# Decoder trunk step: x squares, v scalings, closing steps and the last tile in another order

**Profile.** One profiled execution on the slowest core, in us unless ns is written; L12 is line 12 of the kernel. 1 busy time (PEld: TensorE's weight loads), 2 busy tenths in 40 slices (PEclk: granted clock), 3 DMA queues, 4 the chain that ended last, 5 costly groups with the idle time before them and its releaser, 6 DMA issues.

```text
span 358.5 us, 5587 instructions; the slowest of 8 cores (354.5 to 358.5 us)
## 1 busy us (share of the span) xinstructions
PE 295.0 (82%) x1792; PEld 152.0 (42%) x1792; DVE 188.6 (53%) x346; ACT 123.3 (34%) x215; POOL 106.0 (30%) x150
## 2 busy tenths in 40 slices
PE   0322498696999999599999999998999999979840
PEld 0212243242444444244445544444655557756410
DVE  0321133345465453735778755666774566847682
ACT  2511122208452224512354634344615234141120
POOL 5370652111331721221225425113321212212310
PEclk9999999989899999899999999999999999999995
DMA  6999999999999911057015343201261102860222
GB/s 147 203 170 169 167 168 179 219 212 186 167 181 162 193 52 60 30 133 250 2 59 176 96 141 129 71 0 66 112 184 53 31 0 93 231 178 0 80 99 117
DMA packets 13564, 44.50 MB, mean 124 GB/s; under 512 B 1760, under 2 KB 2144, under 8 KB 12384
## 3 DMA queue, kind: packets, MB, share of 16 engines
q0 software_dynamic: 6176, 21.24, 33.2%
q1 hardware_dynamic: 7360, 22.91, 20.4%
HBM read 51.02 MB, written 8.85 MB: 167 GB/s over the span
## 4 chain that ended last, share of the span: by engine, by line
PE 58%; DMA 15%; DVE 9%; issue 6%; ACT 6%; POOL 4%; DVEq 0%; POOLq 0%; ACTq 0%
PE pb L466 33%; DMA wv_bf<-wv_l 13%; PE pb L660 11%; PE pb L563 9%; DMA xa<-x_p 2%; PE pb L392 2%; ACT junk L367 2%; DVE ob L679 2%; POOL win_bf L343 1%; PE pb L713 1%; PE pb L612 1%; DVE ob L676 1%; DVE ob L701 1%; DVE ob L677 1%; ACT hT L408 1%
## 5 line engine op out<-in xcount | busy, mean ns | idle before, releaser
L466 PE MATMUL pb<-hT,win_bf 128*128 128x512 bf16 (+3 forms) x960 | 181.0, 347 | 4.2 <-ACT vn_bf L581 1.7
L466 PEld LDWEIGHTS pb<-hT,win_bf 128*128 128x128 bf16 x960 | 93.7, 99 | 84.8 <-issue 11.1
L660 PE MATMUL pb<-wout_bf,yT 128*128 128x512 bf16 (+1 forms) x272 | 61.5, 379 | 1.0 <-POOL yT L632 1.0
L681 ACT ACTIVATE junk<-ob 128x1024 bf16<-128x1024 f32 (+1 forms) x17 | 18.0, 1056 | 80.1 <-DVE ob L679 60.9
L632 POOL TENSOR_TENSOR yT<-tmp,tmp 128x512 bf16<-128x512 f32 (+3 forms) x20 | 23.4, 1170 | 65.0 <-DVE tmp L622 48.2
L526 POOL TENSOR_TENSOR yT<-tmp,tmp 128x512 bf16<-128x512 f32 (+3 forms) x20 | 22.4, 1119 | 60.5 <-DVE tmp L521 43.3
L660 PEld LDWEIGHTS pb<-wout_bf,yT 128*128 128x128 bf16 (+1 forms) x272 | 25.6, 98 | 30.5 <-issue 1.4
L507 DVE SCALAR_TENSOR_TENSOR tmp<-spad,pv,tmp 128x512 f32<-128x512 f32 (+2 forms) x40 | 26.7, 668 | 21.0 <-ACT tmp L500 13.1
L563 PE MATMUL pb<-wv_bf,hT 128*128 128x512 bf16 (+1 forms) x136 | 32.0, 394 | 2.9 <-DMA wv_bf<-wv_l 2.9
L392 PE MATMUL pb<-ident,xn 128*128 128x128 bf16 (+1 forms) x136 | 11.8, 238 | 24.7 <-DVE xn L378 16.9
L603 DVE TENSOR_TENSOR tmp<-pb,tmp 128x512 f32<-128x512 f32 (+3 forms) x20 | 11.9, 596 | 33.5 <-ACT tmp L602 33.3
(11 more groups left out here) (77 smaller groups left out, 231.7 us busy)
## 6 DMA issues: line engine op xcount, KB each, us to landing
y_p<-ob SPq DMA_DIRECT2D x16, 512.0 KB, 2.7
xc<-x_p SPq DMA_DIRECT2D x14, 512.0 KB, 7.2
wada<-wada_l POOLq DMA_DIRECT2D x6, 1024.0 KB, 30.5
xa<-x_p POOLq DMA_DIRECT2D x10, 512.0 KB, 35.4
win_bf<-win_l POOLq DMA_DIRECT2D x10, 512.0 KB, 40.2
xa<-x_p SPq DMA_DIRECT2D x8, 512.0 KB, 5.8
wout_bf<-wout_l POOLq DMA_DIRECT2D x2, 1024.0 KB, 60.6
win_bf<-win_l POOLq DMA_DIRECT2D x4, 256.0 KB, 25.5
```

What stands on the lines that cost most here:

```text
L466: ii = pe.matmul(bk.t[:, 0:B.N], lhsT=win_bf[:, m, k, :], rhs=hT[B.h][:, k, 0:B.N], start=(k == 0), stop=(k == 7))
L660: ii = pe.matmul(bk.t[R, :], lhsT=yT[B.y][:, k, ti * 128:ti * 128 + P], rhs=wout_bf[:, n, k, :], start=(k == 0), stop=(k == 7))
L681: op("act", lambda e: e.activation(out=junk[R, :], in_=o[R, :], func=AF.Square, accum_out=st[R, 0:1]), r=[ores], w=[sres, "junk"])
```

**Starting point.**

| what | value |
|---|---|
| time, median of 3 runs | 359.27 us (358.94 to 360.8) |
| the profiled execution's own time | 360.02 us |
| its span, slowest core (all cores) | 358.5 us (354.5 to 358.5) |
| granted TensorE clock by core | 0.973 to 0.978 |
| TensorE matmul busy | 295.0 us, 82% of the span |
| VectorE busy | 188.6 us, 53% |
| ScalarE busy | 123.3 us, 34% |
| GpSimd busy | 106.0 us, 30% |
| chain that ended last | PE 58%, DMA 15%, DVE 9%, issue 6%, ACT 6%, POOL 4% |

**Task.**

```python
h = rms_norm(x, g_norm) * (1 + scale) + shift              # scale, shift, gate from silu(c) @ w_ada
h_a, b_a, c_a, z_a, u_b, v_b, z_b = split(h @ w_in)        # seven parts of width 512
s = c_a * h_a
y_a = b_a * causal_depthwise_conv3(s) * silu(z_a)          # group A
v_n = layer_norm(v_b, g_v, b_v)
y_b = u_b * (tril(w_s) @ v_n + b_s) * silu(z_b)            # group B, chunks of 128 positions
y = concat([y_a, y_b]) @ w_out
out = rms_norm(x + gate * y, g_final)
```

**Change tried.** In the first two blocks, two x squares (tiles 0 and 1 of the next block) are emitted ahead of the v tiles, the first scaling between the steps of v's layer norm, the second right behind it, and the third square ahead of the first transposes; the small matmuls of `bias2_ops` move behind `A1` of step 3. In the last block the closing steps that are left over from the block before move from steps 0 and 1 to steps 2 and 3, behind `V`. One later scaling (`prep_xn(N2, 0)`) moves ahead of the last `GB` step. At the end, two tiles' residual additions go to GpSimd, and the last tile is closed in two halves of 512 columns.

```diff
@@ -542,13 +542,13 @@
             op("dve", fn, r=[("spadB", j) for j in range(4)], w=["ncp_sb"])
             store(ncpT[:, :], ncp_sb[:].rearrange("p j r -> p (j r)"), ["ncp_sb"], "out_ncp")
 
-    def V(B):
+    def V(B, mid=None):
         for kind in ("p", "s"):
             grp = [(ti, P) for ti, P, kd in B.tiles if kd == kind]
             if grp:
-                V_group(B, kind, grp)
-
-    def V_group(B, kind, grp):
+                V_group(B, kind, grp, mid if kind == "p" else None)
+
+    def V_group(B, kind, grp, mid):
         P, n = grp[0][1], len(grp)
         st, sres = nstat()
         mv = st[0:P, 0:8].rearrange("p (t c) -> p t c", c=2)
@@ -573,6 +573,8 @@
            r=[sres], w=[sres])
         op("pool", lambda e: e.tensor_tensor(out=rs, in0=rs, in1=mhalf[0:P, 0:n], op=ALU.pow),
            r=[sres, "mhalf"], w=[sres])
+        if mid is not None:
+            mid()
         op("dve", lambda e: e.scalar_tensor_tensor(out=nm, in0=mv[:, 0:n, 0], scalar=-1.0, in1=rs,
                                                    op0=ALU.mult, op1=ALU.mult), r=[sres], w=[sres])
         for q, (ti, _) in enumerate(grp):
@@ -662,7 +664,7 @@
             return ii
         op("pe", fn, r=[("yT", B.y, k) for k in range(k0, k1)] + [("wout", 0), ("wout", 1)], w=[b0.res, b1.res])
 
-    def C_s1(B, i):
+    def C_s1(B, i, add="dve"):
         ti, P, kind = B.tiles[i]
         R = slice(64, 128) if kind == "s" else slice(0, 128)
         (xt, xr), b0, b1 = cst[(B.i, i)]
@@ -676,11 +678,45 @@
             e.tensor_tensor(out=o[R, 0:512], in0=b0.t[R, :], in1=g[R, 0:512], op=ALU.mult)
             return e.tensor_tensor(out=o[R, 512:1024], in0=b1.t[R, :], in1=g[R, 512:1024], op=ALU.mult)
         op("dve", fn, r=[b0.res, b1.res] + gr, w=[ores])
-        op("dve", lambda e: e.tensor_tensor(out=o[R, :], in0=o[R, :], in1=xt[R, :], op=ALU.add),
+        op(add, lambda e: e.tensor_tensor(out=o[R, :], in0=o[R, :], in1=xt[R, :], op=ALU.add),
            r=[ores, xr], w=[ores])
         op("act", lambda e: e.activation(out=junk[R, :], in_=o[R, :], func=AF.Square, accum_out=st[R, 0:1]),
            r=[ores], w=[sres, "junk"])
         cst[(B.i, i)] = (o, ores, st, sres)
+
+    def C_end1(B, i):
+        (xt, xr), b0, b1 = cst[(B.i, i)]
+        gr = [("gate_p", n) for n in range(2)] + [("gate_h", n) for n in range(2)]
+        ro = nxt("o", NOB)
+        o = ob[ro]
+        st, sres = nstat()
+        for n, bk in ((0, b0), (1, b1)):
+            sl = slice(512 * n, 512 * n + 512)
+            S.alias(("oh", n), [("o", ro)])
+            op("dve", lambda e, bk=bk, sl=sl: e.tensor_tensor(out=o[:, sl], in0=bk.t[:, :], in1=gate_p[:, sl],
+                                                              op=ALU.mult), r=[bk.res] + gr, w=[("oh", n)])
+            op("dve", lambda e, sl=sl: e.tensor_tensor(out=o[:, sl], in0=o[:, sl], in1=xt[:, sl], op=ALU.add),
+               r=[("oh", n), xr], w=[("oh", n)])
+            op("act", lambda e, sl=sl, n=n: e.activation(out=junk[:, sl], in_=o[:, sl], func=AF.Square, scale=D ** -0.5,
+                                                         accum_out=st[:, 2 + n:3 + n]),
+               r=[("oh", n)], w=[sres, "junk"])
+        cst[(B.i, i)] = (o, st, sres)
+
+    def C_end2(B, i):
+        ti, P, kind = B.tiles[i]
+        o, st, sres = cst[(B.i, i)]
+        rs = st[:, 1:2]
+        op("dve", lambda e: e.scalar_tensor_tensor(out=rs, in0=st[:, 2:3], scalar=EPS, in1=st[:, 3:4],
+                                                   op0=ALU.add, op1=ALU.add), r=[sres], w=[sres])
+        op("pool", lambda e: e.tensor_tensor(out=rs, in0=rs, in1=mhalf[:, 0:1], op=ALU.pow),
+           r=[sres, "mhalf"], w=[sres])
+        rows = slice((B.t0 + ti) * 128, (B.t0 + ti + 1) * 128)
+        for n in range(2):
+            sl = slice(512 * n, 512 * n + 512)
+            op("dve", lambda e, sl=sl: e.scalar_tensor_tensor(out=o[:, sl], in0=o[:, sl], scalar=rs, in1=gf_bc[:, sl],
+                                                              op0=ALU.mult, op1=ALU.mult),
+               r=[("oh", n), sres, "gf_bc"], w=[("oh", n)])
+            store(y_p[rows, sl], o[:, sl], [("oh", n)], ("out_y", B.i, i, n))
 
     def C_s2(B, i):
         ti, P, kind = B.tiles[i]
@@ -873,22 +909,23 @@
             if not late:
                 if j < 2:
                     nxp(prep_load, j + 2)
-            if late and j == 3:
-                nxp(prep_sq, 1)
             A1(B, j)
+            if b == 0 and j == 3:
+                bias2_ops()
             if not late:
                 nxp(prep_sq, j + 1)
             elif j == 3:
+                nxp(prep_sq, 2)
                 nxp(prep2, 0, "act")
-                nxp(prep_xn, 1)
-                if b == 1:
-                    nxp(prep_load, 3)
-                nxp(prep_sq, 2)
-            if j < 2 and cq:
+            if j < 2 and cq and not last:
                 C_s3(*cq.pop(0))
                 if cq:
                     C_s2(*cq[0])
             A2(B, j)
+            if last and j >= 2 and cq:
+                C_s3(*cq.pop(0))
+                if cq:
+                    C_s2(*cq[0])
             if not late:
                 nxp(prep2, j, "act")
                 nxp(prep_xn, j + 1)
@@ -902,14 +939,14 @@
                 first_c()
             if late and j == 2:
                 nxp(prep_sq, 0)
+                nxp(prep_sq, 1)
             if j == (1 if last else 2):
-                V(B)
-                if b == 0:
-                    bias2_ops()
+                V(B, (lambda: nxp(prep_xn, 0)) if late else None)
             if late and j == 2:
-                nxp(prep_xn, 0)
+                nxp(prep_xn, 1)
                 if b == 1:
                     nxp(prep_load, 2)
+                    nxp(prep_load, 3)
             if late and j == 3:
                 nxp(prep2, 1, "act")
                 nxp(prep_xn, 2)
@@ -931,6 +968,8 @@
                 nxp(prep_sq, 3)
             if late and j >= 2:
                 prep3(NX, range(4 * j - 8, 4 * j - 4), "both")
+            if j == 3 and N2 is not None and b > 0:
+                prep_xn(N2, 0)
             GB(B, j)
             if late and j < 2:
                 nxp(prep2, 2 + j, "act")
@@ -942,8 +981,6 @@
                 C_step(PV, j, (PV, j + NXC) if j + NXC < npv else None)
             if j == 2 and N2 is not None and b > 0:
                 prep_sq(N2, 0)
-            if j == 3 and N2 is not None and b > 0:
-                prep_xn(N2, 0)
         if b == 0:
             for k in range(8):
                 S.alias(("yT", 1, k), [("wada", 3), ("xa", 6), ("xa", 7)])
@@ -953,17 +990,16 @@
             C_s2(PV, 1)
             C_mm(PV, 2, 0, 8)
             C_s3(PV, 1)
-            C_s1(PV, 2)
+            C_s1(PV, 2, "pool")
             C_mm(B, 0, 0, 8)
-            C_s1(B, 0)
+            C_s1(B, 0, "pool")
             C_s2(PV, 2)
             C_s3(PV, 2)
             C_mm(B, 1, 0, 8)
+            C_end1(B, 1)
             C_s2(B, 0)
-            C_s1(B, 1)
             C_s3(B, 0)
-            C_s2(B, 1)
-            C_s3(B, 1)
+            C_end2(B, 1)
 
     op("sp", lambda e: e.nop(), r=out_res)
     stats = S.emit()
```

**After the run.** Change in run time: -2.5%.

The kernel takes 350.23 us (349.67 to 351.88), against 359.28 us in the same runs: the ratio is 0.9748, with a 95% interval of 0.9705 to 0.979, so 9 us or 2.5% less. The profiled execution's own time is 350.27 us, its span 348.4 us on the slowest core. Of one kernel among the experiments, two of ten executions (381.84 and 401.77 us, with cores of one die at a mean clock of 0.82 to 0.89) are left out of the median.

The account below looks back on a forecast made before the run. TensorE was taken to set the end: 10.7 us from blocks 0 and 1 plus 1.7 from the last block minus 1 in the tail, 11.4, less nearly 1 for new waits: 348.8 us, 8 in 10 between 345.0 and 353.5.

Parts of the forecast that it names:

- the strongest way to the other side: Blocks 0 and 1: late second x tile, its square delaying ScalarE's v scalings; with 2 us more tail, 362 us.

**Why the prediction was right, and where it was off.**

The main cause of the 9 us is that in the first two blocks the second x tile's square and scaled copy were moved out from behind the v scalings and the convolution taps, so that TensorE no longer waits for that copy and its clock no longer falls: this reordering alone, with the last block and the tail as before, took 348.06 us against 358.85 before (ratio 0.9693, 0.9631 to 0.9755).

- Blocks 0 and 1. Forecast were 5.2 and 5.5 us: waits of 1.02 + 2.45 and 3.80 us, and 1.7 us each for matmuls at the lower clock behind them. On core 3 the two stretches got shorter by 5.21 and 5.51 us, over the eight cores by 5.47 and 4.50 us in mean (in block 0 by 4.95 to 5.08 us on the five cores where v's own matmuls ran at the same clock in both traces). That 5.51 fits so well is in part luck: with the reordering alone this stretch got 6.0 us shorter on the three cores without new waits (68.0 us against 73.9), and the later scaling took 0.4 us of that back. The reason given was that the copy stood behind the taps on VectorE: with the copy put back there and the early squares kept, TensorE lost 4.00 and 3.58 us again and the kernel took 361.53 us. One row was misread: the wait of 1.02 us stood ahead of the first tile's transposes, not the second's. It was for the first copy, which VectorE made behind the small bias steps; the change moved that copy too, and no run prices it by itself. What the forecast did not weigh is the square, which it took to be done in time: with the copy ahead of the taps but the square behind the v scalings, waits of 1.44 and 1.99 us were left and the kernel took 352.76 us. Both moves are needed for the whole gain.
- Short new waits in these blocks were expected, from a closely packed ScalarE and from weights that now arrive just in time, with nearly 1 us for all of it. They came, but for the copy of an x tile (1.35 and 1.37 us on two cores) and for the scaled v tiles (0.54 us on four); the late x tile is a mild form of what the forecast named as the strongest way to the other side. In the changed kernel's timeline of core 6, the first square of block 1 waits for the transfer, and TensorE for its copy and then for the v tiles:

```profile
129.06 1.06 ACT L367 ACTIVATE junk<-xa 128x1024 bf16<-128x1024 f32 x1 [7.76 <-DMA xa<-x_p]
...
132.26 0.61 PE L392 MATMUL pb<-ident,xn 128*128 128x128 bf16 x8 [1.35 <-DVE xn L378]
...
135.14 1.89 PE L466 MATMUL pb<-hT,win_bf 128*128 128x512 bf16 x8 [0.54 <-ACT vn_bf L583]
```

  There the stretch from v of block 1 to v of block 2 takes 71.07 us, where core 3 takes 68.44 and every core took 73.9 to 74.2 before.
- The last block was the term that failed. Forecast was a gain of 1.7 us from the v tiles' wait. That wait went on all cores, but the closing steps that were moved behind v made a wait of 1.29 us for a bank and lengthened the wait for the last product from 0.97 to 1.97 us; the stretch got 0.34 us longer on core 3 and 0.52 us in mean, 2.2 us off the forecast. This is more than the 1.4 us by which the forecast of 348.8 us was short. On two cores of eight the last 32 matmuls also fell to the lower clock, 8.75 us instead of 7.07.
- The tail was forecast as a loss of about 1 us, at most 2, by the right mechanism: additions of 2.35 us on GpSimd (forecast 2.5) ahead of the reciprocal root that VectorE's closing of the tile waits for. It measured 1.70 us on core 3 and 1.34 in mean; with the tail alone put back, the stretch from the last matmul to the end was 13.7 us again and the kernel took 348.36 us. The last VectorE step came 1.8 us later behind the last matmul, as forecast, but the part that the smaller last store was to give back was 0.1 us (5.68 instead of 5.78 us from that step to the end).
- One term was missing: the later scaling, put ahead of the last group B step, brought 0.81 us between v of block 2 and v of the last block. It also cost about 0.4 us: all four kernels that have it show a wait of 0.37 to 0.40 us ahead of v of block 2, and the three without it show none.

The other parts of the change, taken together without the reordering of the first two blocks, made the kernel 4 us slower than before (363.24 us, ratio 1.0112, 1.0078 to 1.0147).

**What to carry to other kernels.**

When TensorE waits for a small copy, follow the copy back over all engines that it needs: here its square stood behind other work on ScalarE and its scaling behind other work on VectorE, and moving only the scaling left waits of 1.44 and 1.99 us, moving only the square left them whole. Price such a wait with the matmuls behind it: at the lower clock they cost 1.7 us on top of 2.45 us. And when work is moved off a wait, look at what it is put ahead of: the closing steps in the last block only changed which wait TensorE had.

**What the runs showed of the hardware.**

The length of a wait did not settle by itself whether the clock fell behind it. Before the change it fell on all eight cores behind the waits of 2.45 and 3.80 us (16 matmuls in 5.0 to 5.3 us); in a kernel with the same first two blocks it fell behind the same 2.45 us on five of eight. With the copy put back behind the taps, the same wait of 3.58 us was followed by full speed on four cores and by the lower clock on the other four. Behind the wait ahead of the last 32 matmuls, 1.96 to 2.15 us long, two cores of the changed kernel took 8.75 us and six took 7.07; with the first two blocks as before, at 2.24 to 2.28 us, it was seven and one. What decides it these runs do not show.

GpSimd and VectorE held each other up. In the changed kernel's last block on core 3, two GpSimd products of 256 columns, which take 0.72 us by themselves, take more than twice as long beside closing steps on VectorE:

```profile
305.08 1.57 POOL L526 TENSOR_TENSOR yT<-tmp,tmp 128x256 bf16<-128x256 f32 x1 [5.25 <-DVE tmp L521]
...
309.78 1.70 POOL L526 TENSOR_TENSOR yT<-tmp,tmp 128x256 bf16<-128x256 f32 x1 [2.62 <-DVE tmp L521]
```

Both start while a closing step runs and end 0.58 us behind its end (304.79 + 1.28 and 309.61 + 1.29). In turn the four small copies of L540, which start on VectorE while the second product still runs, take 0.79 us where they took 0.37 before; they are part of the wait of 1.29 us for a bank. The Trainium skill (SBUF — State Buffer, "Who interferes with whom") says that a VectorE instruction with two SBUF inputs and a GpSimd instruction that reads SBUF contend for a shared read interface, and that this is an exclusive lock; the two products agree: both end the same 0.58 us behind the step.
